# Layout of x, the modulation weights and the first projection columns in HBM: one 16 KB run per partition and load

### What does this kernel compute?

```python
mod = silu(c) @ ada_w + ada_b                       # (B, 6*1024), ada_w 1024 x 6144
sh1, sc1, ga1, sh2, sc2, ga2 = split(mod, 6)
h = modulate(rmsnorm(x, ln_mix_g), sh1, sc1)        # x (4, 4096, 1024) float32
proj = h @ w_in                                     # 1024 x 3744
q_lat, kv_lat, k_rope, q_s, k_s, v_s, gl_a, gl_b = split(proj, ...)   # 256, 128, 32, ...
y_mla = mla_attention(q_lat, kv_lat, k_rope, ...)   # causal, 8 heads
y_swa = swa_attention(q_s, k_s, v_s, ...)           # window 128, 16 heads
x = x + ga1 * ((sigmoid(gl_a) * (y_mla @ w_o_mla) + sigmoid(gl_b) * (y_swa @ w_o_swa)) @ w_o)
h = modulate(rmsnorm(x, ln_mlp_g), sh2, sc2)
x = x + ga2 * (square(relu(h @ w_ff1)) @ w_ff2)
return rmsnorm(x, ln_final_g)
```

### Which lines change?

The host lays out xo, xs and ada_w by piece and partition, so that the 8 x 512 float32 values that a load brings to one partition are one run of 16 KB; the first 448 columns of the projection become a tensor of their own, with a run of 14 KB per partition. Destinations, casts, order and waits are as before. The later readers follow the layout: ho_load reads two runs of 2 KB per partition in place of one of 4 KB, halo_load becomes two transfers, and the rest of win2 has narrower rows.

```diff
-    xo_d = din("xo", [D, T])
-    xs_d = din("xs", [D, T])
+    xo_d = din("xo", [4, 128, 8 * 512])
+    xs_d = din("xs", [4, 128, 8 * 512])
...
-    adaw_d = din("ada_w", [D, 6 * D])
+    adaw_d = din("ada_w", [12, 128, 8 * 512])
...
-    win_d = din("win2", [D, 3776])
+    wkvx_d = din("wkvx", [128, 8 * (QC + KVC)])
+    win_d = din("win2", [D, 3776 - QC - KVC])
...
-                src = (xo_d if own else xs_d).rearrange("(kc p) n -> p kc n", p=128)[:, :, 512 * g:512 * g + 512]
+                src = (xo_d if own else xs_d)[g].rearrange("p (kc n) -> p kc n", kc=8)
...
-                src = adaw_d.rearrange("(kc p) n -> p kc n", p=128)[:, :, 512 * i:512 * i + 512]
+                src = adaw_d[i].rearrange("p (kc n) -> p kc n", kc=8)
...
-            load("wkvx", wkvxf, win_d.rearrange("(kc p) n -> p kc n", p=128)[:, :, 0:QC + KVC])
+            load("wkvx", wkvxf, wkvx_d.rearrange("p (kc n) -> p kc n", kc=8))
...
-                sp.dma_start(out=xf[n % 2], in_=xo_d[128 * kc:128 * kc + 128, 1024 * hc:1024 * hc + 1024]).then_inc(
+                sp.dma_start(out=xf[n % 2].rearrange("p (g n) -> p g n", g=2),
+                             in_=xo_d[2 * hc:2 * hc + 2, :, 512 * kc:512 * kc + 512].rearrange("g p n -> p g n")).then_inc(
...
-                src = xs_d[128 * kc:128 * kc + 128, :].rearrange("p (q a b) -> p q a b", a=2, b=128)[:, :, 0, :]
-                sp.dma_start(out=xh[kc % 2].rearrange("p (q b) -> p q b", b=128), in_=src).then_inc(
-                    sem["xh%d" % (kc % 2)], tick("xh%d" % (kc % 2), kc, by=16))
+                for q in range(2):
+                    c0 = 512 * kc + 256 * q
+                    sp.dma_start(out=xh[kc % 2].rearrange("p (g q b) -> p q g b", g=4, b=128)[:, q, :, :],
+                                 in_=xs_d[:, :, c0:c0 + 128].rearrange("g p b -> p g b")).then_inc(
+                        sem[name], tick(name, kc, q, by=16))
...
-                             in_=xo_d.rearrange("(kc p) n -> p kc n", p=128)[:, :, 512 * g:512 * g + 512]).then_inc(
+                             in_=xo_d[g].rearrange("p (kc n) -> p kc n", kc=8)).then_inc(
...
+def _by_piece(a, w):
+
+    n = a.shape[1] // w
+    return np.ascontiguousarray(a.reshape(8, 128, n, w).transpose(2, 1, 0, 3).reshape(n, 128, 8 * w))
```

More of the change, by code:

```diff
@@ L226, in cols @@
         return w.rearrange("(kc p) n -> p kc n", p=128)[:, :, c0:c1]
[L227 to L230, removed]
+    pieces = [(("ada", i), [([8, 512], 0, adaw[i].rearrange("p (kc n) -> p kc n", kc=8))]) for i in range(4, 12)]
+    pieces.append((("qs", 0), [([8, 512], 0, cols(win, 0, 512))]))
+    pieces.append((("kv",), [([8, 256], 0, cols(win, 1024, 1280))]))
+    pieces.append((("qs", 1), [([8, 512], 0, cols(win, 512, 1024))]))
     for m in range(8):
         pieces.append((("mix", m), [
-            ([8, 128], 0, cols(win, 1728 + 128 * m, 1728 + 128 * m + 128)),
-            ([8, 128], 1024, cols(win, 2752 + 128 * m, 2752 + 128 * m + 128)),
+            ([8, 128], 0, cols(win, 1280 + 128 * m, 1280 + 128 * m + 128)),
+            ([8, 128], 1024, cols(win, 2304 + 128 * m, 2304 + 128 * m + 128)),
             ([8, 128], 2048, cols(woswa, 128 * m, 128 * m + 128)),
@@ L1880, in ho_load @@
                 kc, hc = n // 2, n % 2
-                sp.dma_start(out=xf[n % 2], in_=xo_d[128 * kc:128 * kc + 128, 1024 * hc:1024 * hc + 1024]).then_inc(
+                sp.dma_start(out=xf[n % 2].rearrange("p (g n) -> p g n", g=2),
+                             in_=xo_d[2 * hc:2 * hc + 2, :, 512 * kc:512 * kc + 512].rearrange("g p n -> p g n")).then_inc(
                     sem["xf%d" % (n % 2)], tick("xf%d" % (n % 2), n, by=16))
             def halo_load(kc):
-                src = xs_d[128 * kc:128 * kc + 128, :].rearrange("p (q a b) -> p q a b", a=2, b=128)[:, :, 0, :]
-                sp.dma_start(out=xh[kc % 2].rearrange("p (q b) -> p q b", b=128), in_=src).then_inc(
-                    sem["xh%d" % (kc % 2)], tick("xh%d" % (kc % 2), kc, by=16))
+                name = "xh%d" % (kc % 2)
+                for q in range(2):
[3 more added lines that the diff above has]
+                        sem[name], tick(name, kc, q, by=16))
+                also(name, kc)
             def xre_load(g):
                 sp.dma_start(out=xre[g % 2],
-                             in_=xo_d.rearrange("(kc p) n -> p kc n", p=128)[:, :, 512 * g:512 * g + 512]).then_inc(
+                             in_=xo_d[g].rearrange("p (kc n) -> p kc n", kc=8)).then_inc(
                     sem["xre%d" % (g % 2)], tick("xre%d" % (g % 2), g, by=16))
@@ L2004, in _prep_common @@
     common = {
-        "ada_w": np.ascontiguousarray(inp["ada_w"][0], f),
+        "ada_w": _by_piece(np.asarray(inp["ada_w"][0], f), 512),
         "adabT": colT(inp["ada_b"][0], 48),
         "gains": np.ascontiguousarray(gains),
-        "win2": np.ascontiguousarray(win2),
+        "wkvx": _by_piece(win2[:, :448], 448)[0],
+        "win2": np.ascontiguousarray(win2[:, 448:]),
         "wuq": np.ascontiguousarray(wuq),
@@ L2040 @@
         m = dict(common)
-        m["xo"] = np.ascontiguousarray(xT[:, cols[:T]])
-        m["xs"] = np.ascontiguousarray(xT[:, cols[T:]])
+        m["xo"] = _by_piece(xT[:, cols[:T]], 512)
+        m["xs"] = _by_piece(xT[:, cols[T:]], 512)
         m["cT"] = np.ascontiguousarray(c[b].reshape(8, 128).T)
```

### What did one profiled run look like?

The page is one execution under the profiler, slowest core; times in us unless marked ns, Lnnn a source line. Parts: engine busy times, 40 slices in busy tenths (PEclk is TensorE's granted clock), DMA queues, the critical chain, the costliest instruction groups (busy, mean ns, idle before and its releaser), DMA issues.

```text
span 1297.5 us, 19906 instructions; the slowest of 8 cores (1293.6 to 1297.5 us)
## 1 busy us (share of the span) xinstructions
PE 1206.5 (93%) x6578; PEld 563.9 (43%) x6578; DVE 676.5 (52%) x985; ACT 633.7 (49%) x747; POOL 221.1 (17%) x181
## 2 busy tenths in 40 slices
PE   0589998999999999999999999999999999999997
PEld 0234444444444463333444444444444444444445
DVE  3279556556566327998322225654434443444367
ACT  1378877788788716998322225751023013103333
POOL 3131456120037101010533220100000000000000
PEclk9799999999999999999999999999999999999999
DMA  9993964140247203330638325195041223000015
GB/s 167 205 164 53 181 150 97 34 65 2 34 72 139 35 1 29 29 30 1 58 30 121 97 33 137 38 158 91 1 65 33 33 39 60 1 1 1 1 74 188
DMA packets 97505, 89.11 MB, mean 69 GB/s; under 512 B 37200, under 2 KB 83072, under 8 KB 97280
## 3 DMA queue, kind: packets, MB, share of 16 engines
q0 software_dynamic: 72640, 51.03, 29.8%
q1 hardware_dynamic: 24768, 36.81, 9.4%
HBM read 127.02 MB, written 8.41 MB: 104 GB/s over the span
## 4 chain that ended last, share of the span: by engine, by line
PE 83%; DVE 6%; issue 5%; DMA 4%; ACT 1%; POOL 0%; DVEq 0%; another core or an unknown queue 0%; ACTq 0%; POOLq 0%
PE psb L474 83%; DMA arena<-ada_w 4%; DVE arena L1011 1%; DVE arena L1143 1%; DVE arena L1008 1%; DVE arena L1218 1%; DVE arena L1217 1%; DVE arena L1145 0%; DVE arena L1014 0%; ACT arena L1540 0%; DVE arena L1224 0%; POOL arena L1721 0%; ACT arena L1428 0%; ACT arena L1582 0%
## 5 line engine op out<-in xcount | busy, mean ns | idle before, releaser
L474 PE MATMUL psb<-arena 128*128 128x512 bf16 (+5 forms) x6578 | 1206.5, 348 | 83.8 <-DMA arena<-ada_w 33.8
L474 PEld LDWEIGHTS psb<-arena 128*128 128x128 bf16 (+2 forms) x6578 | 563.9, 99 | 726.2 <-issue 185.3
L1540 ACT ACTIVATE arena<-psb 128x1536 bf16<-128x1536 f32 (+1 forms) x182 | 255.9, 1449 | 56.7 <-PE psb L474 54.5
L1011 DVE TENSOR_TENSOR arena<-arena 128x512 bf16<-128x512 f32 (+3 forms) x225 | 164.2, 730 | 142.9 <-ACT arena L1679 130.4
L1679 ACT ACTIVATE arena<-psb 128x512 f32<-128x512 f32 x128 | 76.4, 597 | 300.6 <-PE psb L474 298.8
L1011 DVE TENSOR_TENSOR arena<-psb,arena 128x512 f32<-128x512 f32 (+3 forms) x196 | 125.1, 655 | 177.7 <-PE psb L474 171.7
L1008 DVE SCALAR_TENSOR_TENSOR arena<-psb,arena 128x512 f32<-128x512 f32 (+1 forms) x168 | 121.9, 726 | 134.5 <-PE psb L474 133.9
L1625 ACT ACTIVATE arena<-psb,arena 128x512 f32<-128x512 f32 x48 | 33.0, 687 | 113.9 <-PE psb L474 113.9
L1636 ACT ACTIVATE arena<-arena 128x512 bf16<-128x512 f32 (+1 forms) x72 | 41.6, 580 | 53.2 <-DVE arena L1008 53.2
L1817 POOL TENSOR_TENSOR arena<-arena 128x512 bf16<-128x512 f32 x32 | 40.4, 1265 | 150.7 <-DVE arena L1011 150.7
L1597 ACT ACTIVATE arena<-psb 128x1024 bf16<-128x1024 f32 x64 | 62.0, 1021 | 7.9 <-PE psb L474 7.9
(11 more groups left out here) (70 smaller groups left out, 358.4 us busy)
## 6 DMA issues: line engine op xcount, KB each, us to landing
arena<-w_ff POOLq DMA_DIRECT2D x16, 1024.0 KB, 14.5
arena<-ada_w POOLq DMA_DIRECT2D x12, 1024.0 KB, 18.9
arena<-xo SPq DMA_DIRECT2D x16, 512.0 KB, 6.9
arena<-xo SPq DMA_DIRECT2D x4, 2048.0 KB, 8.2
out<-arena SPq DMA_DIRECT2D x12, 512.0 KB, 2.9
arena<-xo POOLq DMA_DIRECT2D x4, 1024.0 KB, 28.2
arena<-xs POOLq DMA_DIRECT2D x4, 1024.0 KB, 36.6
arena<-xs SPq DMA_DIRECT2D x8, 512.0 KB, 5.6
```

The source lines that it names most:

```text
L474: return pe.matmul(out, lhsT=lhsT, rhs=rhs, start=first, stop=last)
L1011: return dve.tensor_tensor(out=out, in0=in0, in1=in1, op=op)
L1540: act.activation(out=Pt[k % NP][:, 0:512 * nb], in_=psum_all[:, 512 * sb:512 * (sb + nb)], func=AF.Exp, scale=SC_MLA).then_inc(sem["exp"], ...
```

### How fast was the old version?

| | before |
|---|---|
| time, median | 1298.97 us |
| time of the profiled execution | 1299.12 us |
| its span, slowest core (all cores 1293.6 to 1297.5) | 1297.5 us |
| PE busy | 1206.5 us, 93% |
| DVE, ACT, POOL busy | 676.5, 633.7, 221.1 us |
| busy tenths of PE in the first ten of 40 slices (32.4 us each) | 0 5 8 9 9 9 8 9 9 9 |
| busy tenths of the DMA engines in them | 9 9 9 3 9 6 4 1 4 0 |
| DMA packets and MB in the span | 97505, 89.11 |
| xre loads, 2048.0 KB each, SyncE, issue to landing | 8.2 us |

### What was predicted before the run?

The prediction took the DMA engines as the bound, with a 48.07 us wait for ada_w at the start; saving 10 to 15%, 4 to 6 us, gave 1294 us as likeliest, range 1285 to 1301.

### What happened to the run time?

The kernel now needs 1.4% more time.

The changed kernel takes 1317.48 us (median of four runs, 1316.50 to 1319.34) against 1298.88 us before (also four runs): ratio 1.0143, 95% interval 1.0125 to 1.0161. That is 18.6 us slower. In some runs, whatever the kernel, half of the cores are slower and the time is 8 to 17% longer; the ratios here leave such runs out, the medians given beside them do not.

What follows compares the result with a forecast made beforehand.

Steps and rivals of the forecast that it cites:

- The kernel is bound by its DMA engines at the start: Start of the kernel: two dynamic queues keep the 16 engines full, 80.1% and 27.0% in the first 80 us.
- the sum that took all loads ahead of the last ada piece as one stream, 42 of 48 us: Start: five cast loads and the projection columns, six times 1024 packets at 110 ns on 16 engines, make 42 us.
- let the start shift as a whole: Start: the x pieces behind ada_w gain alike, so the whole start moves earlier by 4 to 6 us.
- the 48 us: Start: the chain waits 48.07 us for the ada_w loads before TensorE gets going.
- 10 to 15% of the packets' time can go, since most of it is bytes: Loads at the start: of 110 ns a packet only the part not due to bytes goes, saving 4 to 6 us.
- The strongest way to the other side: Start: long packets alternate less finely, columns or small tables come late; about 4 us more, 1303 us; slower has chance 0.12.
- The crowding in HBM: Loads at the start: runs 16 KB apart crowd the same part of HBM; shares the 4 us growth, no own chance.
- The later readers of x cost nothing at the end: After the start: later reads of x, with shorter runs or more transfers, run under a busy TensorE; no cost.

### Why was the prediction wrong?

The main cause: with x and ada_w in runs of 16 KB, the DMA engines serve SyncE's queue only one row for each such run. So the small tables queued there came up to 31.6 us late (the last at 47.6 us in place of 16.0), and the first projection columns behind them 28 us (58.75 us in place of 30.5); VectorE could not form the weight wx from them, and TensorE could not begin to project. With x and ada_w at the same place in HBM but read in runs of 2 KB, and with the shorter runs and extra transfers of the later reads of x kept, the kernel took 1301.40 us, 1.0000 of the time before; with the long runs it takes 1.0143 of it. The two queues (q0 is GpSimd's, q1 SyncE's) from 18 to 30 us, first before the change, then after it (packets, MB, share of the 16 engines):

```profile
DMA packets 2001, 2.65 MB, mean 221 GB/s; under 512 B 31, under 2 KB 2001, under 8 KB 2001
q0 software_dynamic: 1166, 1.18, 64.7%
q1 hardware_dynamic: 835, 1.47, 44.5%
```

```profile
DMA packets 561, 2.07 MB, mean 173 GB/s; under 512 B 312, under 2 KB 312, under 8 KB 312
q0 software_dynamic: 281, 2.04, 99.9%
q1 hardware_dynamic: 280, 0.03, 3.5%
```

Before, SyncE's queue moved 1.47 MB in these 12 us; after, 0.03 MB. After, it got as many turns as the other, 280 to 281, but its turns were rows of a few bytes to some hundred, and each waited for a turn of GpSimd's queue, 0.999 x 12 us x 16 / 281 = 683 ns in the mean. The turns were one for one before as well, as long as the columns were on their way. The kernel before, from 18 to 27 us:

```profile
q0 software_dynamic: 737, 0.74, 54.2%
q1 hardware_dynamic: 736, 1.32, 53.5%
```

So the rule of sharing did not change; the other queue's turn became 683 ns long in place of 0.542 x 9 us x 16 / 737 = 106 ns. The size fits: between the landing of gains (one of the small tables, at 30.0 us) and that of the last one stand 20 rows on each engine, and for each of the five loads the trace has one packet of 4 bytes more on each engine; 25 turns x 683 ns = 17.1 us, and 17.6 us were measured. The Trainium skill, "DMA: Bandwidth & Descriptors", section "Queues, rings and completion order", says that an engine takes turns between queue rows at the granularity of a packet, and gives 9 to 17 descriptors as typical of a packet. The turns are what the trace shows; the 9 to 17 are not, for counted in contiguous runs it was one to one, with 16 KB runs as with 2 KB runs.

Point by point:

- **The kernel is bound by its DMA engines at the start.** Right, but incomplete. The first queue's share rose to 99.9%, so the engines were full. The step that failed is the sum that took all loads ahead of the last ada piece as one stream, 42 of 48 us, and let the start shift as a whole. By it the ada pieces land last; after the change they were there at 40.9 us and the columns only at 58.75. What counts is which load ends last on each queue, and the change moved the sharing between the queues much more than the speed. The chain from which the 48 us were read shows only the path that ended last: TensorE did not wait for its end at 53.44 us to get going, but projected x piece 0 from 36.41 us, and the columns that it needs for that landed at 30.5 us, about 5 us before they would have held it up.
- **10 to 15% of the packets' time can go, since most of it is bytes.** About right in size, as far as it can be read. In the two stretches above about 1150 of the first queue's 1166 packets are short runs (1.18 MB at 1 KB written each), and 561 - 312 = 249 of its 281 are long ones (2.04 MB at 8 KB); the others have a few bytes. Eight short runs took 8 x 0.647 x 12 us x 16 / 1150 = 864 ns, one long run of the same bytes at most 0.999 x 12 us x 16 / 249 = 770 ns, 11% less. The comparison is rough, since the other queue moved 1.47 MB in one stretch and 0.03 MB in the other. The last ada piece that TensorE needs at the start landed at 4.0 + 36.9 = 40.9 us, against 53.4 before. By the engines' time, five loads of 128 such runs save 5 x 128 x 94 ns / 16 = 3.8 us of these 12.5. The columns' 1.8 MB, pushed behind, are a larger part: 1024 packets x 102 ns (0.445 x 12 us x 16 / 835) / 16 = 6.5 us. The cause of the other 2 us is open. Nothing of it reached the end, because wx was missing until the columns landed.
- **The strongest way to the other side: long packets take turns less finely and the columns come later.** This was the right mechanism, put at 4 us and at a small chance; the columns came 28 us late. What costs is the rows ahead of them: the small tables go through one row at a time, 0.88 us a row from gains to the last one, and that moved the last table from 16.0 to 47.6 us. The columns themselves have only 8 rows on an engine now, and these took 11.2 us. The crowding in HBM named with it does not show: the same place read in short runs costs nothing, 1.0000 of the time before.
- **The later readers of x cost nothing at the end.** Right. The first re-read of x for the normalized copy starts at 149.8 us in place of 132.6, the first for the residual at 697.5 in place of 678.8: the lag is 17.2 us there and 18.7 here, so nearly all of the 18.6 us is there by 150 us.

Of the 28 us by which the columns came late, 23.1 reached the first projection (36.41 us before, 59.52 after), since before it had also waited for x. At TensorE's next step, its work on ada pieces 0 and 1, it was 17.6 us (53.68 and 71.24): before, that step had waited for its loads as well, and now they were there.

Three more runs bear the mechanism out. With the columns alone put back to rows of 1792 B, so that they needed 64 turns on an engine in place of 8, the kernel took 1326.77 us. With the columns alone in their long run, and x and ada_w in runs of 2 KB as before, it took 1300.42 us, no different from before, so the columns' own run does no harm. With the columns moved ahead of four of the small tables they landed at 43.9 us, and still the kernel took about 1316 us: the next load of SyncE on the path, wuq, met the following 16 KB runs of x and took 30.7 us in place of 12.2. So it is the queue and not one load. Whether the long runs would gain if none of SyncE's loads had to be served beside them was not tried.

### What carries over to other kernels?

When a change makes the runs of one DMA queue longer, count the rows that the other queues still have to pass on each engine and multiply by the time of one long run (here 25 turns of 683 ns gave 17.1 us, against 17.6 measured); tables of 128 rows each are the dearest then, even if they hold 2 KB. A load that lands earlier is worth nothing if a neighbour that the same consumer needs lands later, so write down for each queue when its last needed load lands. And check the packets of the two queues against each other in the stretch in question: counts as equal as 281 to 280 with bytes as unequal as 2.04 to 0.03 MB are the sign.

### What did the runs show of the hardware that was not expected?

- Two queues that both had work were served one run for one run in these stretches, whatever the runs' lengths: 281 to 280 packets and 627 to 627 with 16 KB runs against rows of under 2 KB, 737 to 736 with 2 KB runs against rows of 1792 B, 78 to 81 with 2 KB runs against 14 KB runs.
- A 16 KB run took at most 770 ns of an engine's time and eight 2 KB runs 864 ns, both with the cast to bfloat16, with less traffic of the other queue beside the long runs.
- GpSimd issues a load of long runs in 0.56 us in place of 0.91 (medians of the four first ada loads). With the short runs in the new place it was 0.91 us again.
- Reading the groups in reverse order, with a negative step, made no difference to the time: 1.0000 of the kernel before.
